# Causal key ranges in the token indexer of a hybrid attention block: steps of four heads by 32 neighbouring queries

## The chip, the cores and the metric

One Trainium2 chip, one program on all 8 of its cores. The metric is the device time of the slowest core, in microseconds. Core c holds the 128 queries c, c + 8, c + 16, ... of the 1,024 tokens ("own" queries, one a partition), and every core has all keys. The cores exchange nothing.

## The reference

One decoder layer over x (1 x 1024 x 2048, float32). The RMS-normalised x goes through one input projection; group A is stick-breaking attention (8 heads x 128), group B sparse attention over the 256 keys that a small indexer picks for each query. Both go through norms, gates and one output projection. The indexer, which the change touches:

```python
q_i = partial_rope(iq.reshape(B, S, 16, 64), positions)
k_i = partial_rope(ik.reshape(B, S, 1, 64), positions)[:, :, 0, :]
w_i = iw * (16 ** -0.5)
...
rel = relu(einsum('btid,bsd->btis', q_i, k_i) * 64 ** -0.5)   # head i, query t, key s
score = einsum('btis,bti->bts', rel, w_i)
score = where(causal[None], score, -inf)                       # key s <= query t
_, sel = top_k(score, 256)
```

## The kernel before

TensorE (PE) multiplies in fp32r with operands split in a high and a low part, so most products are three matmuls. Weights come in units by DMAs that SyncE (SP) issues; each is worked off in pieces: ScalarE (ACT) makes the high part `w_hi` (L895), VectorE (DVE) the low part `w_lo` (L1151), PE multiplies (L1475, L1476, L1478). A ring lets ACT and DVE work four pieces ahead of PE (`SPLIT` = 4). The order on each engine is one list of pieces `WP`, walked with the same index p by all engines; a table says which other work stands at which piece. GpSimd (POOL) issues the stores and some loads.

The stages, by the clock of the profiled execution: products of the joint and own weights; "folds" of the keys' weights (to 304 us); for the eight row blocks of the stick-breaking attention ("rows" 7 to 0, row i has 128 (i + 1) keys), the raw scores, then a sigmoid on ACT, a scan on DVE and weights `share` (to about 398 us); then `stick`, 16 steps k in which PE weighs x with those weights while DVE finds the 256 best keys of each query in 32 rounds of `max` and `match_replace` over `work`; then the sparse heads and the output.

The indexer is laid between the pieces of rows 5 and 4. `q_parts` holds for each of 16 heads the high and low halves of 128 own queries (64 + 64 partitions). For head n, PE multiplies it with `k_hi` and `k_lo` over all 1,024 keys (L1516, L1517: four matmuls of 512 columns) into one of two banks of `rel`; ACT takes the relu (L1011); DVE adds it, times the head's weight `iw[:, n]`, to `work` (L1337), which was loaded with the causal mask (L805). 16 heads stand in five pieces: four in the last piece of row 5, three in each of row 4's four. `ALONE_END` is the last piece of row 4; pieces `ALONE_END + 1` to `+ 16` are rows 3, 2, 1 and 0, four each. A row's block goes DVE `stage` (L1233), POOL's strict mask (L832), ACT's two sigmoids (L1023, L1030), DVE's scan (L1240) and product (L1244). At `ALONE_END + 4` to `+ 7` PE turns the stored weights of rows 7 to 5 (L1645), which SP loads back (L711) once row 4's pieces are done. `SPLIT_X_AT` sets the first two splits of x (`s_x_hi`, `s_x_lo`) at `ALONE_END + 10` and `+ 14`. PE fills in with the first products of `stick` while the last rows are scanned.

## Time and profile before

| | us |
|---|---|
| median of 3 runs | 623.72 (623.13 to 624.01) |
| the profiled execution, its own time | 625.33 |
| its span on the slowest core (3) | 623.5 |
| spans of the 8 cores | 614.6 to 623.5 |
| PE busy | 594.3 (95%) |
| DVE busy | 455.9 (73%) |
| ACT busy | 323.1 (52%) |
| POOL busy | 58.8 (9%) |

The profiled execution took 625.33 us, of which 1.8 us lie around the span; it is 1.6 us above the median of the runs. All times of day in this document ("at 366 us") count from the start of core 3's span. The clock granted to TensorE is 1.00 of full speed in all stretches used here.

### The profile page before, as it was taken

To read this page: it belongs to the slowest core of one execution; us is meant where nothing else is said; L and a number is where in the kernel's file an instruction comes from. 1 tells how busy PE (TensorE), PEld (TensorE's weight loads), DVE (VectorE), ACT (ScalarE), POOL (GpSimd) and SP (SyncE) were. 2 spreads that over 40 slices of the span, in tenths; PEclk is the share of its full clock that TensorE was granted. 3 is DMA by queue.
4 is the path that set the end of the run, shared out by engine and by line. 5 is a ranking of instruction groups with operands and counts; after the bars stand their busy time and mean duration, and the time that the engine had idled before them with its cause. 6 is when DMAs were issued, how large, how long until landed. Compare 5 with 4: busy or idle time off the path is not lost.

```text
span 623.5 us, 8629 instructions; the slowest of 8 cores (614.6 to 623.5 us)
## 1 busy us (share of the span) xinstructions
PE 594.3 (95%) x3201; PEld 505.3 (81%) x3201; DVE 455.9 (73%) x664; ACT 323.1 (52%) x514; POOL 58.8 (9%) x74
## 2 busy tenths in 40 slices
PE   8999999999999999999898999999999999989993
PEld 6888867788777778999787989998988889968772
DVE  4999286777666783652668878679999998487884
ACT  6886375686566672142246647432332133566862
POOL 0100020000000001032010000000020204211000
PEclk8999999999999999999999999999999999999997
DMA  7795589998999999779362156319836662198782
GB/s 249 215 286 182 198 245 298 279 303 251 301 299 296 277 267 292 254 244 266 99 207 71 52 148 212 123 47 251 249 104 188 213 203 82 47 301 295 208 267 67
DMA packets 44281, 131.52 MB, mean 211 GB/s; under 512 B 5056, under 2 KB 13520, under 8 KB 43984
## 3 DMA queue, kind: packets, MB, share of 16 engines
q1 hardware_dynamic: 39776, 116.34, 61.3%
q0 software_dynamic: 4176, 14.50, 6.9%
q8 instruction: 25, 0.41, 0.3%
q10 hardware_dynamic: 288, 0.14, 0.1%
q14 instruction: 16, 0.13, 0.1%
HBM read 117.00 MB, written 13.17 MB: 209 GB/s over the span
## 4 chain that ended last, share of the span: by engine, by line
PE 57%; DVE 17%; DMA 10%; issue 9%; ACT 3%; POOL 1%; SPq 1%; ACTq 0%; POOLq 0%; DVEq 0%
PE acc L1475 7%; PE acc L1476 7%; PE acc L1478 6%; DVE work L1371 3%; PE acc_own L1484 3%; DVE best L1369 3%; PE acc_own L1486 3%; PE acc_own L1485 3%; PE acc L1659 3%; PE acc L1658 3%; PE acc L1657 3%; DVE w_lo L1151 3%; DVE s_x_lo L1358 2%; PE acc_own L1670 2%; DMA keys_other<-proj 2%
## 5 line engine op out<-in xcount | busy, mean ns | idle before, releaser
L1151 DVE TENSOR_TENSOR w_lo<-raw,w_hi 128x512 fp32r<-128x512 f32 x139 | 93.9, 689 | 55.9 <-ACT w_hi L895 55.2
L895 ACT ACTIVATE w_hi<-raw 128x512 fp32r<-128x512 f32 x139 | 86.2, 630 | 66.6 <-PE acc L1478 33.0
L1475 PE MATMUL acc<-y,w_hi 128*128 128x512 f32 (+3 forms) x240 | 86.8, 362 | 3.4 <-DVE w_hi L1148 2.0
L1476 PE MATMUL acc<-y,w_hi 128*128 128x512 f32 (+3 forms) x240 | 85.8, 358 | 0.0
L1478 PE MATMUL acc<-y,w_lo 128*128 128x512 f32 (+3 forms) x208 | 72.9, 350 | 0.0
L1657 PE MATMUL acc<-s_w_hi,s_x_hi 128*128 128x512 f32 (+1 forms) x192 | 67.0, 349 | 2.0 <-DVE s_x_lo L1358 2.0
L1484 PE MATMUL acc_own<-w_hi,own_hi 128*128 128x512 f32 x160 | 65.0, 407 | 1.8 <-DVE w_lo L1151 1.8
L1659 PE MATMUL acc<-s_w_hi,s_x_lo 128*128 128x512 f32 (+1 forms) x192 | 66.5, 347 | 0.0
L1658 PE MATMUL acc<-s_w_lo,s_x_hi 128*128 128x512 f32 (+1 forms) x192 | 66.4, 346 | 0.0
L1485 PE MATMUL acc_own<-w_lo,own_hi 128*128 128x512 f32 x160 | 63.4, 396 | 0.0
L1486 PE MATMUL acc_own<-w_hi,own_lo 128*128 128x512 f32 x160 | 63.3, 396 | 0.0
L1061 ACT ACTIVATE s_u_out<-acc,g 128x1024 f32<-128x1024 f32 x16 | 17.8, 1114 | 77.8 <-PE acc L1659 77.8
L1475 PEld LDWEIGHTS acc<-y,w_hi 128*128 128x128 f32 x240 | 45.6, 190 | 11.4 <-issue 2.8
L1476 PEld LDWEIGHTS acc<-y,w_hi 128*128 128x128 f32 x240 | 45.5, 190 | 6.7
L1478 PEld LDWEIGHTS acc<-y,w_lo 128*128 128x128 f32 x208 | 39.3, 189 | 4.9
L1657 PEld LDWEIGHTS acc<-s_w_hi,s_x_hi 128*128 128x128 f32 x192 | 36.2, 188 | 7.1 <-DVE s_x_lo L1358 2.7
L1484 PEld LDWEIGHTS acc_own<-w_hi,own_hi 128*128 128x128 f32 x160 | 30.1, 188 | 12.4 <-DVE w_lo L1151 5.3
L1658 PEld LDWEIGHTS acc<-s_w_lo,s_x_hi 128*128 128x128 f32 x192 | 36.2, 188 | 4.3
L1659 PEld LDWEIGHTS acc<-s_w_hi,s_x_lo 128*128 128x128 f32 x192 | 36.2, 188 | 4.3
L1369 DVE MAX8 best<-work 128x8 f32<-128x1024 f32 x32 | 39.2, 1225 | 0.6
L1371 DVE MATCH_REPLACE8 work<-best,work 128x1024 f32<-128x1024 f32 x32 | 38.7, 1208 | 0.0
L1486 PEld LDWEIGHTS acc_own<-w_hi,own_lo 128*128 128x128 f32 x160 | 30.1, 188 | 7.3
(346 smaller groups left out, 1207.8 us busy)
## 6 DMA issues: line engine op xcount, KB each, us to landing
raw<-in_w_own SPq DMA_DIRECT2D x54, 512.0 KB, 7.1
raw<-in_w_fold SPq DMA_DIRECT2D x16, 512.0 KB, 6.2
s_x_raw<-in_x_nat SPq DMA_DIRECT2D x16, 512.0 KB, 5.2
s_v_raw<-in_w_sbv SPq DMA_DIRECT2D x16, 512.0 KB, 5.8
raw<-in_w_out SPq DMA_DIRECT2D x16, 512.0 KB, 7.1
a_wo_raw<-in_w_out SPq DMA_DIRECT2D x16, 512.0 KB, 7.8
left<-in_w_own SPq DMA_DIRECT2D x15, 512.0 KB, 6.7
folded<-fold_out POOLq DMA_DIRECT2D x8, 768.0 KB, 7.0
```

The source lines that it names most:

```text
L895: nc.scalar.activation(w_hi[r][:, 0:width], src[:, cols], ACT.Copy).then_inc(hi_made, 1)
L1151: nc.vector.tensor_tensor(w_lo[r][:, 0:width], src[:, cols], w_hi[r][:, 0:width].bitcast(F32), ALU.subtract).then_inc(lo_made, 1)
L1369: nc.vector.max(best[:], work[:]).then_inc(topk_step, 1)
L1475: nc.tensor.matmul(out, w_hi[r][:, cols], high, start=k == 0, stop=False)
L1476: mm = nc.tensor.matmul(out, w_hi[r][:, cols], low, start=False, stop=is_ik(p) and k == KT - 1)
L1478: mm = nc.tensor.matmul(out, w_lo[r][:, cols], high, start=False, stop=k == KT - 1)
L1484: nc.tensor.matmul(out, own_hi[:, k, :], w_hi[r][:, cols], start=k == 0, stop=False)
L1485: nc.tensor.matmul(out, own_hi[:, k, :], w_lo[r][:, cols], start=False, stop=False)
L1486: mm = nc.tensor.matmul(out, own_lo[:, k, :], w_hi[r][:, cols], start=False, stop=k == KT - 1)
L1657: nc.tensor.matmul(out, x_hi[k % 2][:, tile], rows_hi[:, rows], start=j == 0, stop=False)
L1658: nc.tensor.matmul(out, x_hi[k % 2][:, tile], rows_lo[:, rows], start=False, stop=False)
L1659: mm = nc.tensor.matmul(out, x_lo[k % 2][:, tile], rows_hi[:, rows], start=False, stop=j == end - 1)
```

## The change

The 16 steps of the indexer are no longer 16 heads of 128 queries by 1,024 keys. A step (g, i) takes four heads (group g) by the 32 neighbouring own queries of range i, again 128 partitions; those queries lie among the first 256 (i + 1) tokens, so the step covers 256 (i + 1) keys: 1024, 768, 512, 256, four times over. `q_parts` is written in that order, by ACT and DVE, with patterns of 32 elements (4x8x32 in place of 1024). Four sums, one for each range, take the place of `work`: partition 32 h + q holds the sum over the heads of its h, so the four h of a query are still to be added, and they lie in different partitions. POOL therefore stores the four sums to memory (`index_nat`, 1.31 MB), loads the causal mask (0.52 MB, before into `work`, now into `relus[1]`), zeros for keys beyond a range (`blank`, 0.79 MB, into `index_parts`) and then the sums back (1.31 MB) so that query q's four parts stand in one partition. One addition of two parts is on POOL (`join_last_two`), two on DVE (`join_heads`, at `ALONE_END + 8`), one on DVE ahead of the top-k rounds (`join_rest`). The indexer's weights `iw` are moved to the new layout through memory by five small DMAs of POOL, which stand where the causal load stood, with a wait for the first of them ahead of the other four. The first x splits wait for the first join.

```diff
+INDEX_GROUPS = IDX_HEADS // REP
+INDEX_STEPS = [(g_, i_) for g_ in range(INDEX_GROUPS) for i_ in reversed(range(RANGES))]
+IW_MOVED = 16 * (1 + REP)
+SUMS_STORED, SUMS_MOVED = IW_MOVED + 16 * RANGES, IW_MOVED + 2 * 16 * RANGES
+HEADS_JOINED = len(INDEX_STEPS) + 3
+
+
+def index_head(h, g):
+
+    return IDX_HEADS // 2 * (g // 2) + 2 * h + g % 2
...
+JOIN_AT = ALONE_END + 8
...
+            index_parts = alloc(indexed, "index_parts", [P, REP, SEQ])
...
+        few, some = q_idx[:].rearrange("p h d -> p (h d)"), twice[:].rearrange("p h e d -> p (h e d)")
+        index_sums = [few[:, 0:TILE_KEYS], few[:, TILE_KEYS:3 * TILE_KEYS], some[:, 0:3 * TILE_KEYS], work[:]]
+        iw_tiles = own_ang[:, 0:INDEX_GROUPS * RANGES]
...
+        def step_keys(n):
+
+            return TILE_KEYS * (INDEX_STEPS[n][1] + 1)
+
+        def of_tiles(n):
+
+            half = IDX_HEADS // 2
+            return q_parts[:, n * half:(n + 1) * half, :].rearrange("p t (h q) -> p h t q", h=REP)
...
-                elif kind == "keys" and n == 3:
-                    pool.wait_ge(trig_out, 32)
-                    pool.wait_ge(key_step, 4)
-                    pool.dma_start(work[:], a["causal"]).then_inc(causal_in, 16)
+
+            def move_indexer_weights():
+                pool.wait_ge(iw_ready, 1)
+                pool.wait_ge(trig_step, TRIG_STEPS)
+                pool.dma_start(iw_nat, iw[:]).then_inc(moved, 16)
+                pool.wait_ge(moved, 16)
+                for h in range(REP):
+                    dst = iw_tiles[TILE_Q * h:TILE_Q * (h + 1), :].rearrange("q (i g) -> q i g", i=RANGES)
+                    src = iw_nat[:, INDEX_GROUPS * h:INDEX_GROUPS * (h + 1)].rearrange("(i q) g -> q i g", i=RANGES)
+                    pool.dma_start(dst, src).then_inc(moved, 16)
+
+            def store_index_sums():
+
+                pool.wait_ge(head_summed, len(INDEX_STEPS))
+                pool.wait_ge(moved, IW_MOVED)
+                for i in range(RANGES):
+                    pool.dma_start(index_nat[:, bias_cols(i)], index_sums[i]).then_inc(moved, 16)
+                pool.dma_start(relus[1][:], a["causal"]).then_inc(causal_in, 16)
+                for i in range(RANGES - 1):
+                    at = TILE_KEYS * (i + 1)
+                    blank = a["blank"][:, 0:REP * (SEQ - at)].rearrange("q (h n) -> q h n", h=REP)
+                    pool.dma_start(index_parts[TILE_Q * i:TILE_Q * (i + 1), :, at:SEQ], blank).then_inc(causal_in, 16)
+
+            def load_index_sums():
+
+                pool.wait_ge(moved, SUMS_STORED)
+                for i in range(RANGES):
+                    dst = index_parts[TILE_Q * i:TILE_Q * (i + 1), :, 0:TILE_KEYS * (i + 1)]
+                    pool.dma_start(dst, index_nat[:, bias_cols(i)].rearrange("(h q) n -> q h n", h=REP)).then_inc(moved, 16)
+
+            def join_last_two():
+
+                pool.wait_ge(moved, SUMS_MOVED)
+                pool.wait_ge(causal_in, 16 * RANGES)
+                second, third = (index_parts[:, h, :] for h in (2, 3))
+                nc.gpsimd.tensor_tensor(second, second, third, ALU.add).then_inc(ones_set, 1)
...
+                if p == END["fold", FOLDS - 1]:
+                    move_indexer_weights()
+                if p == ALONE_END + 1:
+                    store_index_sums()
+                if p == ALONE_END + 2:
+                    load_index_sums()
+                if p == ALONE_END + 5:
+                    join_last_two()
...
-                    nc.scalar.activation(relus[n % 2][:], rel[n % 2][:].rearrange("p s n -> p (s n)"),
+                    nc.scalar.activation(relus[n % 2][:, 0:step_keys(n)], rel[n % 2][:].rearrange("p s n -> p (s n)")[:, 0:step_keys(n)],
...
             def split_x(k):
-                    act.wait_ge(scored, IDX_HEADS)
-                    act.wait_ge(head_summed, IDX_HEADS)
+                    act.wait_ge(head_summed, len(INDEX_STEPS) + 1)
             def scale_sums(k):
+                else:
+                    act.wait_ge(head_summed, HEADS_JOINED)
...
             def sum_head(n):
+                g_, i = INDEX_STEPS[n]
                 dve.wait_ge(relued, n + 1)
-                if n:
-                    dve.wait_ge(head_summed, n)
-                else:
-                    dve.wait_ge(causal_in, 16)
-                    dve.wait_ge(iw_ready, 1)
-                nc.vector.scalar_tensor_tensor(work[:], relus[n % 2][:], iw[:, n:n + 1], work[:],
-                                               ALU.mult, ALU.add).then_inc(head_summed, 1)
+                if n == 0:
+                    dve.wait_ge(moved, IW_MOVED)
+                    dve.wait_ge(trig_out, 32)
+                total, rel_n = index_sums[i], relus[n % 2][:, 0:step_keys(n)]
+                weight = iw_tiles[:, INDEX_GROUPS * i + g_:INDEX_GROUPS * i + g_ + 1]
+                if g_ == 0:
+                    nc.vector.tensor_scalar(total, rel_n, weight, None, ALU.mult).then_inc(head_summed, 1)
+                    return
+                dve.wait_ge(head_summed, n - RANGES + 1)
+                nc.vector.scalar_tensor_tensor(total, rel_n, weight, total, ALU.mult, ALU.add).then_inc(head_summed, 1)
+
+            def join_heads():
+
+                first, second = (index_parts[:, h, :] for h in (0, 1))
+                dve.wait_ge(moved, SUMS_MOVED)
+                dve.wait_ge(causal_in, 16 * RANGES)
+                nc.vector.tensor_tensor(work[:], first, relus[1][:], ALU.add).then_inc(head_summed, 1)
+                dve.wait_ge(head_summed, len(INDEX_STEPS) + 1)
+                nc.vector.tensor_tensor(work[:], work[:], second, ALU.add).then_inc(head_summed, 1)
+
+            def join_rest():
+
+                dve.wait_ge(ones_set, 4)
+                dve.wait_ge(head_summed, len(INDEX_STEPS) + 2)
+                nc.vector.tensor_tensor(work[:], work[:], index_parts[:, 2, :], ALU.add).then_inc(head_summed, 1)
...
+                if p == JOIN_AT:
+                    join_heads()
...
+            join_rest()
             for k in range(KT):
...
-                    for s in range(SEQ // HALF):
-                        toks = slice(s * HALF, (s + 1) * HALF)
-                        nc.tensor.matmul(rel[n % 2][:, s, :], q_parts[:, n, :], k_hi[:, toks], start=True, stop=False)
-                        mm = nc.tensor.matmul(rel[n % 2][:, s, :], q_parts[:, n, :], k_lo[:, toks], start=False, stop=True)
+                    g_, i = INDEX_STEPS[n]
+                    tile = q_parts[:, RANGES * g_ + i, :]
+                    for s in range(0, step_keys(n), HALF):
+                        toks = slice(s, min(s + HALF, step_keys(n)))
+                        to = rel[n % 2][:, s // HALF, 0:toks.stop - s]
+                        nc.tensor.matmul(to, tile, k_hi[:, toks], start=True, stop=False)
+                        mm = nc.tensor.matmul(to, tile, k_lo[:, toks], start=False, stop=True)
...
+        "blank": np.zeros((TILE_Q, REP * (SEQ - TILE_KEYS)), np.float32),
...
+    iw = iw[:, [index_head(h, g) for h in range(REP) for g in range(INDEX_GROUPS)]]
```

DVE's order where the heads stand. Before, from the first heads on (`L1337` is one head's weighted sum):

```order
L1151 TENSOR_TENSOR w_lo<-raw,w_hi 128x512
L1240 SCALAR_TENSOR_TENSOR left<-left 128x896
L1244 TENSOR_TENSOR share<-share,left 128x895
L1337 SCALAR_TENSOR_TENSOR work<-relus,iw,work 128x1024 x4
L1151 TENSOR_TENSOR w_lo<-raw,w_hi 128x512
L1233 TENSOR_TENSOR stage<-acc,rstd 128x768
L1337 SCALAR_TENSOR_TENSOR work<-relus,iw,work 128x1024 x3
```

The same place of the changed kernel (`work`, `twice` and `q_idx` are the four sums, `own_ang` the moved weights):

```order
L1407 TENSOR_SCALAR work<-relus,own_ang 128x1024
L1407 TENSOR_SCALAR twice<-relus,own_ang 128x768
L1407 TENSOR_SCALAR q_idx<-relus,own_ang 128x512
L1407 TENSOR_SCALAR q_idx<-relus,own_ang 128x256
L1221 TENSOR_TENSOR w_lo<-raw,w_hi 128x512
L1303 TENSOR_TENSOR stage<-acc,rstd 128x768
L1410 SCALAR_TENSOR_TENSOR work<-relus,own_ang,work 128x1024
L1410 SCALAR_TENSOR_TENSOR twice<-relus,own_ang,twice 128x768
L1410 SCALAR_TENSOR_TENSOR q_idx<-relus,own_ang,q_idx 128x512
```

Nothing has moved; the steps have 1024, 768, 512 and 256 columns in turn. DVE's order at piece `ALONE_END + 8`, before; the two `w_lo` in one row are those of the first two pieces of row 0, the next two its last ones:

```order
L1233 TENSOR_TENSOR stage<-acc,rstd 128x384
L1351 SCALAR_TENSOR_TENSOR s_w_lo<-sc,rstd_col,s_w_hi 128x128 x4
L1151 TENSOR_TENSOR w_lo<-raw,w_hi 128x512 x2
L1240 SCALAR_TENSOR_TENSOR left<-left 128x384
L1244 TENSOR_TENSOR s_causal<-s_causal,left 128x383
L1358 TENSOR_TENSOR s_x_lo<-s_x_raw,s_x_hi 128x1024
L1151 TENSOR_TENSOR w_lo<-raw,w_hi 128x512 x2
```

And in the changed kernel:

```order
L1303 TENSOR_TENSOR stage<-acc,rstd 128x384
L1438 SCALAR_TENSOR_TENSOR s_w_lo<-sc,rstd_col,s_w_hi 128x128 x4
L1417 TENSOR_TENSOR work<-index_parts,relus 128x1024
L1419 TENSOR_TENSOR work<-work,index_parts 128x1024
L1221 TENSOR_TENSOR w_lo<-raw,w_hi 128x512 x2
L1310 SCALAR_TENSOR_TENSOR left<-left 128x384
```

Two additions now stand ahead of the `w_lo` of all four pieces of row 0. POOL's order in the changed kernel, from row 4's strict mask to row 2's:

```order
L895 TENSOR_TENSOR stage<-stage,strict 128x128
L849 DMA index_nat<-q_idx 128x256
...
L849 DMA index_nat<-work 128x1024
L850 DMA relus<-in_causal 128x1024
L854 DMA index_parts<-in_blank 32x4x768
...
L861 DMA index_parts<-index_nat 32x4x256
L861 DMA index_parts<-index_nat 32x4x512
L861 DMA index_parts<-index_nat 32x4x768
L861 DMA index_parts<-index_nat 32x4x1024
L895 TENSOR_TENSOR stage<-stage,strict 128x128
```

Before, POOL's last five strict masks (`L832`, rows 4 to 0) stood in a row with nothing between them. Now twelve DMAs, with a wait for the stores ahead of the last four of them, stand between row 4's and row 3's, and the 128x1024 addition of `join_last_two`, with a wait for the loads, between row 3's and row 2's.

## Rows read from the trace of the kernel before

**Rows 1.** The profile page's head: span, then an engine's busy time and instructions.

```profile
span 623.5 us, 8629 instructions; the slowest of 8 cores (614.6 to 623.5 us)
```

**Rows 2.** Windows of core 3: stretch, length, busy us of five engines, clock, DMA share, GB/s.

```profile
331.00:363.30 32.30, 32.24 (x179) 28.95 (x180) 28.65 (x26) 19.72 (x22) 2.56 (x3) 1.00 0.13 47
366.00:382.00 16.00, 16.00 (x90) 14.31 (x89) 10.45 (x19) 9.85 (x20) 0.92 (x2) 1.00 0.99 302
390.00:412.00 22.00, 22.00 (x152) 20.35 (x152) 12.22 (x23) 8.69 (x18) 0.91 (x2) 1.00 0.29 96
```

**Rows 3.** Timeline of PE: start us, duration us, instruction; 256 and 512 columns.

```profile
342.15 0.28 PE L1475 MATMUL acc<-y,w_hi 128*128 128x256 f32 x1
342.27 0.28 PE L1476 MATMUL acc<-y,w_hi 128*128 128x256 f32 x1
...
342.50 0.40 PE L1516 MATMUL acc_own<-k_hi,q_parts 128*128 128x512 f32 x1
342.74 0.39 PE L1517 MATMUL acc_own<-k_lo,q_parts 128*128 128x512 f32 x1
```

**Rows 4.** Groups by line and shape, 304 to 412 us: busy us, mean ns, idle before.

```profile
L1337 DVE SCALAR_TENSOR_TENSOR work<-relus,iw,work 128x1024 f32<-128x1024 f32 x16 | 20.6, 1285 | 3.7 <-ACT relus L1011 3.1
```

**Rows 5.** Waits of PE, 300 to 372 us: total us, times, longest.

```profile
PE acc_own L1516 <- DVE q_parts L1327: 2.6, 1, 2.6
```

**Rows 6.** Timeline of POOL around the indexer, idle before and releaser in brackets.

```profile
311.73 1.36 POOL L832 TENSOR_TENSOR stage<-stage,strict 128x128 f32<-128x128 f32 x1 [6.24 <-DVE stage L1233]
313.04 0.58 POOL L805 DMA_DIRECT2D work<-in_causal  x1
324.94 0.54 POOL L839 DMA_DIRECT2D weights<-share  x1 [11.31 <-DVE share L1244]
...
366.29 0.46 POOL L832 TENSOR_TENSOR stage<-stage,strict 128x128 f32<-128x128 f32 x1 [9.92 <-DVE stage L1233]
376.42 0.46 POOL L832 TENSOR_TENSOR stage<-stage,strict 128x128 f32<-128x128 f32 x1 [9.67 <-DVE stage L1233]
```

**Rows 7.** Timeline of ACT: its first sigmoid of row 3.

```profile
377.88 0.62 ACT L1023 ACTIVATE left<-stage 128x512 f32<-128x512 f32 x1
```

**Rows 8.** SP's issue at 363 us; and the page's DMA issues: KB each, us to landing.

```profile
363.32 1.28 SPq L711 DMA_DIRECT2D s_v_raw<-weights  x3
...
freq<-in_inv_freq POOLq DMA_DIRECT2D x1, 0.5 KB, 7.2
```

**Rows 9.** DMA queues: packets, MB, share of 16 engines; whole span, 366 to 382, 275 to 290 us.

```profile
q0 software_dynamic: 4176, 14.50, 6.9%
...
q1 hardware_dynamic: 2907, 4.81, 98.0%
...
q0 software_dynamic: 647, 2.26, 58.3%
```

**Rows 10.** Timeline of DVE: `w_lo` of row 0's four pieces, and a split of x.

```profile
389.24 0.68 DVE L1151 TENSOR_TENSOR w_lo<-raw,w_hi 128x512 fp32r<-128x512 f32 x1
390.40 0.69 DVE L1151 TENSOR_TENSOR w_lo<-raw,w_hi 128x512 fp32r<-128x512 f32 x1 [0.48 <-ACT w_hi L895]
...
392.46 1.22 DVE L1358 TENSOR_TENSOR s_x_lo<-s_x_raw,s_x_hi 128x1024 fp32r<-128x1024 f32 x1
393.60 1.29 DVE L1151 TENSOR_TENSOR w_lo<-raw,w_hi 128x512 fp32r<-128x512 f32 x2
```

**Rows 11.** Timeline of PE: the first matmuls of row 0's first and third piece.

```profile
392.30 0.22 PE L1475 MATMUL acc<-y,w_hi 128*128 128x128 f32 x1
...
395.23 0.27 PE L1475 MATMUL acc<-y,w_hi 128*128 128x128 f32 x1
```

**Rows 12.** Timeline of POOL and DVE at 451 us.

```profile
451.10 4.58 POOL L859 TENSOR_TENSOR g_silu<-g_silu,g_gate 128x2048 f32<-128x2048 f32 x1 [49.98 <-ACT g_silu L1113]
452.98 3.77 DVE L1358 TENSOR_TENSOR s_x_lo<-s_x_raw,s_x_hi 128x1024 fp32r<-128x1024 f32 x1 [1.85 <-ACT s_x_hi L1055]
```

More of the change, by code:

```diff
@@ L442, in blocks_of, with project @@
     return [(j, i) for j in range(j0, j1)]
-def project(nc, sem, a, own_nat, folded, weights, proj, trig, own_trig, rstd_col, work, best, ident, stage, joint_hi, joint_lo, y, sel_bias, sparse, gates, head, sc, acc_own, lent, attend_with):
+def project(nc, sem, a, own_nat, iw_nat, index_nat, folded, weights, proj, trig, own_trig, rstd_col, work, best, ident, stage, joint_hi, joint_lo, y, sel_bias, sparse, gates, head, sc, acc_own, lent, attend_with):
     with ExitStack() as ctx:
@@ L498, in project @@
             twice = alloc(indexed, "twice", [P, IDX_HEADS // 2, 2, IDX_DIM])
-            q_parts = alloc(indexed, "q_parts", [P, IDX_HEADS, P], F32R)
-            k_lo = alloc(indexed, "k_lo", [P, SEQ], F32R)
-            k_hi = alloc(indexed, "k_hi", [P, SEQ], F32R)
+            with ExitStack() as products:
+                q_parts = alloc(products, "q_parts", [P, IDX_HEADS, P], F32R)
+                k_lo = alloc(products, "k_lo", [P, SEQ], F32R)
+                k_hi = alloc(products, "k_hi", [P, SEQ], F32R)
+            index_parts = alloc(indexed, "index_parts", [P, REP, SEQ])
         x_hi = [sb(f"s_x_hi{r}", [P, SEQ], F32R) for r in range(2)]
@@ L1001, in indexer @@
                     act.wait_ge(fold_stored[1], 16 * FOLDS // 2)
-                    heads = slice(n * IDX_HEADS // 2, (n + 1) * IDX_HEADS // 2)
-                    nc.scalar.activation(q_parts[:, heads, :].rearrange("p h s -> p (h s)"),
-                                         rel[n][:].rearrange("p s n -> p (s n)"), ACT.Copy).then_inc(q_hi_made, 1)
+                    nc.scalar.activation(of_tiles(n), of_heads(n), ACT.Copy).then_inc(q_hi_made, 1)
                 elif kind == "head":
@@ L1322, in split_turned @@
             def split_turned(n):
[L1324 removed]
                 dve.wait_ge(q_hi_made, n + 1)
[L1326 to L1328 removed]
+                low = of_tiles(n)[IDX_DIM:P]
+                nc.vector.tensor_tensor(low, of_heads(n)[IDX_DIM:P], low.bitcast(F32), ALU.subtract).then_inc(q_ready, 1)
@@ L1367, in round_of_eight @@
                 if n == 0:
[L1368 removed]
+                    dve.wait_ge(head_summed, HEADS_JOINED)
                 nc.vector.max(best[:], work[:]).then_inc(topk_step, 1)
@@ L2455, in attend_with @@
             return attend(ctx, nc, sem, a, proj, sel_bias, ident, stage, work, sparse, gates, head, sc, acc_own, lent, out, *between)
-        project(nc, sem, a, own_nat, folded, weights, proj, trig, own_trig, rstd_col, work, best, ident, stage, joint_hi, joint_lo,
+        project(nc, sem, a, own_nat, iw_nat, index_nat, folded, weights, proj, trig, own_trig, rstd_col, work, best, ident, stage, joint_hi, joint_lo,
                 y, sel_bias, sparse, gates, head, sc, acc_own, lent, attend_with)
```

15 lines of the change are left out of this document (7 added, 8 removed).

## The prediction

> **What bounds the kernel now.** I read the page's head first for the span [rows 1], then the windows by stage: PE is busy for 32.24 of the 32.30 us in which the indexer's steps stand among the pieces of rows 5 and 4, and for 22.00 of the 22 us from 390 on [rows 2]. So PE's own work sets the pace there, and whatever is taken off PE in 331 to 363 us is time, unless a wait takes its place. DVE is near it in the first stretch (28.65 of 32.30) and slack in the last (12.22 of 22). The waits of PE show one stall by the indexer, 2.6 us before its first matmul, for the low half of `q_parts` [rows 5]; it ends a chain that starts with a load at 316 us and has nothing to do with the number of columns, so I leave it as it is. The DMA view is what speaks against the change: from 366 to 382 us the engines are full, share 0.99 at 302 GB/s [rows 2], with SP's loads that follow the three `weights` at 363.32 [rows 8]: four units of rows 1 and 0, three chunks of x. The changed kernel puts its own transfers into just this stretch.
>
> **What is removed.** Matmuls of 512 columns start 0.24 us apart (342.50, 342.74), those of 256 columns 0.12 us apart [rows 3]. A group of four heads had 16 of 512 columns, 3.7 us at 0.232 us each (four in 0.93 us). A group of four steps has 8 of 512 (1024: four, 768: two, 512: two) and 4 of 256 (768: two, 256: two): 1.86 + 0.47 = 2.3 us. Four groups: 4 x 1.38 = **5.5 us less PE**. DVE had 16 sums of 1285 ns, 20.6 us [rows 4]; at a mean of 640 of 1024 columns they cost about 13.9 us with the fixed part (0.87 us each), 6.7 us less. DVE then has 28.65 - 6.7 = 22 us of work in a stretch of 26.8 us, so PE stays the bound: where DVE has its lump of scan, product and `w_lo`, PE can be four steps ahead of it (two banks, two relus), with the row's own matmuls between them. The short steps of 256 columns are covered by the same matmuls. The whole 5.5 us arrives at `ALONE_END`.
>
> **What is added early.** The strided `q_parts` copies move as many elements; I take them at no cost. The five small DMAs for `iw` stand on POOL where the causal load stood at 313.04, behind row 7's mask and ahead of row 7's store at 324.94 [rows 6]. That store is on a chain: it frees `share` for ACT's sigmoid of row 6, which stands ahead of the `q_parts` copy that PE's 2.6 us stall waits for. A small DMA of POOL landed after 7.2 us at the slowest [rows 8]: 313.1 + 0.6 + 7.2 = 320.9, four more issues at 0.56 us, 323.1. That is 1.8 us ahead of 324.94: hidden, and each us beyond it would be a us of PE, where two bounds give 0 and about 2 us. DVE needs the weights only at its first sum, ten us later.
>
> **What is added behind the steps.** All times below are those of before less 5.5. POOL's mask of row 4 at 366.29 becomes 360.8 [rows 6], then the first store is issued. Eight DMAs at 0.58 us, then the wait for the stores. POOL has to be back for row 3's mask, at 376.42 - 5.5 = 370.9, which ACT needs at 377.88 - 5.5 = 372.4 [rows 6, 7]. Its queue q0 paid 6.9% of 623.5 us for 14.50 MB, 43.0 us or 2.97 us a MB of all 16 engines, and in 275 to 290 us, where stores and loads into a part of the partitions stood behind one another, 58.3% of 15 us for 2.26 MB, 3.87 us a MB [rows 9]. The stores' 1.31 MB at 2.97, sharing the engines half and half, take 7.8 us: landed at 368.6, four issues, free at 371: hidden. At 3.87 they take 10.1 us, mask of row 3 ends at 373.7, 1.3 us late, of which about 1 us would reach PE through ACT's queue (the splits of the turned weights stand behind it).
>
> Then the loads. The added bytes are 1.31 + 0.52 + 0.79 + 1.31 = 3.93 MB: **11.7 us** of full engines at 2.97, 15.2 at 3.87. I take the lower, since these packets (2.6 KB on average, 1,536 of them) are nearer to q0's mean of 3.5 KB than to anything small; the upper is a rival. SP's own transfers take 0.98 x 16 = 15.7 us for 4.81 MB [rows 9]. The full stretch starts at 366 - 5.5 = 360.5 and would end at 360.5 + 15.7 + 11.7 = 387.9; SP's last two transfers (1.05 MB at 3.27 us a MB, 3.4 us) stand behind POOL's last, so **the sums are back at 384.5**.
>
> **What waits for them.** DVE reaches `join_heads` just before the `w_lo` of row 0's first piece, 389.24 - 5.5 = 383.7 [rows 10]. POOL's addition wants the same loads and goes first. A POOL operation of 128x2048 takes 4.58 us [rows 12], so one of 128x1024 about 2.3; and DVE's `s_x_lo`, 1.22 us alone [rows 10], took 3.77 us beside it [rows 12] and ended 1.1 us after POOL's end: a two-input operation of DVE waits for POOL's whole instruction. So POOL adds 384.5 to 386.8, DVE's two additions (2 x 1.22, the price of a 128x1024 operation with two inputs in memory) end at 389.2, `w_lo` of row 0's first piece at 389.9. PE wants it at 392.30 - 5.5 = 386.8 [rows 11]: **stall of 3.1 us**. What is late next: the third piece's `w_lo`, behind scan, product and `s_x_lo`. From 389.24 to 394.29 are 5.05 us, 0.48 of them idle [rows 10], so it ends 4.6 us after the join, at 393.8; PE reaches that piece 2.9 us after the first (395.23 - 392.30) [rows 11], at 392.8: **1.0 us more**. POOL's mask of row 2, queued behind its addition, is done at 387.3 and ACT's sigmoids at 388.4, before the scan can start. Afterwards DVE has slack, and `join_rest` (1.22 us) fits in a gap of 2.7 us ahead of the third `s_x_lo`.
>
> The Trainium skill, "SBUF — State Buffer", section "SBUF: two separate sides", says that the port pair that GpSimd and VectorE share is an exclusive lock held for a whole instruction, against VectorE operations with two SBUF inputs. By that rule, the trace agrees (3.77 for 1.22 us), and the sum with it is the one above; if the two additions ran side by side instead, 2.3 us of the first stall would go.
>
> **Sum**: -5.5 + 3.1 + 1.0 = **-1.4 us**; on the profiled execution's 625.33 this is 623.9, on the median of 623.72 it is **622.3**. From the first products of `stick` on nothing is tied to anything but PE and DVE, so I let the shift run to the end.
>
> **Rivals.**
>
> *The transfers land earlier.* The Trainium skill, "DMA: Bandwidth & Descriptors", section "Queues, rings and completion order", says that each DMA engine takes a packet from each queue in turn. As a mechanism of this kernel, worked out from rows: POOL's 1,536 packets then pass with as many of SP's 2,907, which are smaller; those cost 15.7 x 1536 / 2907 = 8.3 us, and the sums are back at 361.4 + 11.7 + 8.3 = 381.4. POOL has added by 383.7, DVE's additions end at 386.2, the first piece is in time and the third, at 390.8 against 389.7, costs 1.1 us: -4.4 us, **619.3**. For it: q0's packets are the larger ones. Against it: 302 GB/s already stands at share 0.99, and one slow engine of the 16 holds up a whole transfer.
>
> *The transfers are dearer, and the kernel is slower.* Place: `join_heads` at `ALONE_END + 8`. At 3.87 us a MB the sums are back at 388.0, DVE is through at 392.7, `w_lo` at 393.4: 6.6 + 1.0 - 5.5 = +2.1 us, **625.8**, and with row 3's mask late 1 us more. It decides from sums that are back after 385.9, where stall and gain are equal. For it: the 275 to 290 stretch is the likest one to the new transfers.
>
> The Trainium skill, "SBUF — State Buffer", section "Door 1: The DMA port swizzle", says that a transfer's bandwidth goes with the number of SBUF ports that its partitions reach, and that one of 32 partitions reaches half of them. The 2.10 MB of zeros and sums come in by 32 partitions each; an estimate by that page's 436 GB/s halved is 9.6 us for them in place of 6.2, which is this rival. No row shows a load into 32 partitions by itself.
>
> *No change.* The join comes between the two, sums back at 384.7 to 387.2: within 1.25 us of before.
>
> That the change doesn't shorten PE's work can be left out: the order of the instructions has 256 columns where 512 stood.
>
> **How the numbers follow.** Forecast 0.39 (gain of 1.3 to 3.3 us), early transfers 0.14, no change 0.18, dearer transfers 0.29. Least change is 0.2%, 1.25 us, about what a measurement of this kernel can tell. Faster 0.53, same 0.18, slower 0.29. The range goes from a join that costs almost nothing (-5.3 us, 618.4) to sums back at 388 and mask 3 late (+3.1, 626.8).
>
> **What the profile would show.** PE's stretch of indexer steps shorter by 5.5 us, with no new wait. DMA share near 1 for 27 us from 360 on. DVE idle before its first `index_parts` addition, released by a DMA or by POOL; that addition longer than 1.22 us; PE waiting for `w_lo` twice at row 0's pieces, 4 us in all. Wrong it would be if PE waits for ACT or DVE among the steps, if row 7's store is late (a longer stall at the first step), if POOL comes late to row 3's mask, or if the sums are back before 381 or after 388.

## The result and the profile after

The changed kernel took 634.30 us (632.88 to 635.54, 4 runs) where the kernel before took 623.66 (623.13 to 624.01): ratio 1.0171, 95% interval 1.0142 to 1.0199, **10.7 us slower**, outside the range and on the other side. In some executions of any of these kernels the cores of one die stand at a lower clock and need several per cent more; all times and ratios in this document leave these out, and where a kept trace is of one, a core of the other die is read. The page's head:

```profile
span 633.6 us, 8620 instructions; the slowest of 8 cores (621.5 to 633.6 us)
```

The windows of the slowest core, 3 (columns as in [rows 2]; the first is the steps' stretch, now 25.2 us, the last two are new):

```profile
331.00:356.20 25.20, 25.20 (x158) 23.63 (x157) 20.62 (x25) 14.61 (x22) 1.90 (x3) 1.00 0.16 55
366.00:382.00 16.00, 12.16 (x72) 10.97 (x71) 9.37 (x18) 8.41 (x19) 2.65 (x5) 0.93 1.01 284
390.00:412.00 22.00, 16.23 (x74) 15.18 (x73) 14.15 (x19) 7.03 (x15) 5.68 (x4) 0.65 0.39 147
380.50:386.30 5.80, 5.80 (x21) 5.70 (x22) 2.97 (x7) 1.61 (x5) 0.00 (x0) 0.50 1.05 231
397.20:413.80 16.60, 16.26 (x64) 14.95 (x65) 8.82 (x16) 5.70 (x13) 0.91 (x2) 0.50 0.34 127
```

The steps' stretch is as forecast: PE has no gap in it, DVE works 20.6 us in 25.2. Row 4's mask on POOL starts at 358.51 instead of 366.29 [rows 6], 7.8 us earlier; 1.6 us of it were there at the first step already (the stall of [rows 5] is 0.9 us in this execution). Then it goes wrong. PE's waits from 366 to 412 us (before: one of 0.6 us):

```profile
PE acc L1565 <- DVE w_lo L1221: 5.4, 1, 5.4
PE acc_own L1738 <- DVE s_w_lo L1433: 2.5, 1, 2.5
PE sc L1738 <- DVE s_w_lo L1433: 1.3, 1, 1.3
```

PE's timeline, matmuls of 384 columns ahead of the first stall and behind the second:

```profile
374.13 0.34 PE L1566 MATMUL acc<-y,w_hi 128*128 128x384 f32 x1
374.30 0.34 PE L1568 MATMUL acc<-y,w_lo 128*128 128x384 f32 x1
...
382.04 0.52 PE L1566 MATMUL acc<-y,w_hi 128*128 128x384 f32 x1
382.36 0.52 PE L1568 MATMUL acc<-y,w_lo 128*128 128x384 f32 x1
```

The same matmul started every 0.17 us ahead of the stalls and every 0.32 us behind. The granted clock stands at 0.50, the lower of its two levels (1.2 of 2.4 GHz), for 5.8 us behind the first two waits and for 16.6 us behind the third; before it stood at 1.00 there [rows 2]. At half speed 22.4 us of matmuls are 11.2 us of work. So the account of the slowest core is: steps -5.5, stalls 9.3 - 0.6 = +8.7, clock +11.2; together +14.4, and the last `s_w_lo` (the low part of the last turned weights), 13.0 us later by the clock of a core that was 1.6 us ahead, agrees (406.36 before, 419.38 now). Some 3 us are recovered by the end: from there on PE is idle for 15.0 us where it was 17.2, and the granted clock is 0.99 for 0.98.

What ended the waits. POOL's timeline (answers [rows 6]):

```profile
323.28 0.56 POOL L902 DMA_DIRECT2D weights<-share  x1 [1.61 <-DVE share L1314]
...
371.95 2.17 POOL L861 DMA_DIRECT2D index_parts<-index_nat  x4 [8.46 <-DMA index_nat<-work]
374.14 0.47 POOL L895 TENSOR_TENSOR stage<-stage,strict 128x128 f32<-128x128 f32 x1
391.70 3.38 POOL L868 TENSOR_TENSOR index_parts<-index_parts 128x1024 f32<-128x1024 f32 x1 [17.09 <-DMA index_parts<-index_nat]
395.04 1.43 POOL L895 TENSOR_TENSOR stage<-stage,strict 128x128 f32<-128x128 f32 x1
```

ACT's (answers [rows 7]):

```profile
374.65 0.63 ACT L1092 ACTIVATE left<-stage 128x512 f32<-128x512 f32 x1 [3.79 <-POOL stage L895]
378.81 0.63 ACT L966 ACTIVATE w_hi<-raw 128x512 fp32r<-128x512 f32 x1 [0.60 <-DMA raw<-folded]
392.11 0.63 ACT L966 ACTIVATE w_hi<-raw 128x512 fp32r<-128x512 f32 x1 [5.28 <-DMA raw<-folded]
```

DVE's (answers [rows 10]):

```profile
391.65 1.23 DVE L1417 TENSOR_TENSOR work<-index_parts,relus 128x1024 f32<-128x1024 f32 x1 [3.66 <-DMA index_parts<-index_nat]
392.92 3.25 DVE L1419 TENSOR_TENSOR work<-work,index_parts 128x1024 f32<-128x1024 f32 x1
396.08 0.94 DVE L1221 TENSOR_TENSOR w_lo<-raw,w_hi 128x512 fp32r<-128x512 f32 x1
```

Three things end late at once: POOL comes to row 3's mask only when the stores have landed, and ACT waits 3.79 us for it; the sums are back at 391.65 (the forecast's 384.5, less 1.6 for this core's frame, was 382.9: 8.8 us late), and DVE's second addition, beside POOL's, takes 3.25 us, 2 us more than the first; and ACT waits 5.28 us for a unit of `folded`, one of **SP's own loads**, which the forecast did not have on its list. The DMA view from 357 to 392 us, queues (answers [rows 9]) and issues with the us to landing:

```profile
q1 hardware_dynamic: 2976, 5.13, 56.3%
q0 software_dynamic: 1056, 3.93, 40.1%
...
raw<-folded SPq DMA_DIRECT2D x4, 512.0 KB, 22.1
...
index_parts<-index_nat POOLq DMA_DIRECT2D x1, 512.0 KB, 18.1
```

The same issues of the kernel before, 350 to 400 us:

```profile
raw<-folded SPq DMA_DIRECT2D x4, 512.0 KB, 10.5
```

A unit of `folded` took 22.1 us to land for 10.5. Which of the three matters is what the experiments ask.

### The profile page after: what moved, and what is told of

Its sections match the earlier page's. It is cut to its first block, busy times and chain, and to the rows that moved or that the text cites. A ratio compares the mean times of both kernels' runs of the same rounds, so it can differ in the third digit from the quotient of the medians.

```text
span 633.6 us, 8620 instructions; the slowest of 8 cores (621.5 to 633.6 us)
## 1 busy us (share of the span) xinstructions
PE 597.0 (94%) x3185; PEld 510.3 (81%) x3185; DVE 451.1 (71%) x667; ACT 319.2 (50%) x514; POOL 69.5 (11%) x91
## 4 chain that ended last, share of the span: by engine, by line
PE 51%; DVE 18%; DMA 13%; issue 10%; ACT 3%; POOL 3%; SPq 1%; ACTq 0%; POOLq 0%; DVEq 0%
PE acc L1565 6%; PE acc L1566 6%; PE acc L1568 4%; PE acc_own L1574 4%; PE acc_own L1575 4%; PE acc_own L1576 4%; DVE work L1458 3%; DVE best L1456 3%; DMA index_parts<-index_nat 3%; PE acc L1752 3%; PE acc L1751 3%; PE acc L1750 3%; DVE w_lo L1221 3%; DMA raw<-in_w_kv 2%; DVE s_x_lo L1445 2%
## 5 line engine op out<-in xcount | busy, mean ns | idle before, releaser
L1565 PE MATMUL acc<-y,w_hi 128*128 128x512 f32 (+3 forms) x240 | 89.8, 374 | 12.1 <-DVE w_lo L1221 8.2
L1566 PE MATMUL acc<-y,w_hi 128*128 128x512 f32 (+3 forms) x240 | 88.6, 369 | 0.0
L1568 PE MATMUL acc<-y,w_lo 128*128 128x512 f32 (+3 forms) x208 | 75.8, 364 | 0.0
L1565 PEld LDWEIGHTS acc<-y,w_hi 128*128 128x128 f32 x240 | 48.6, 202 | 19.9 <-issue 11.1
L1566 PEld LDWEIGHTS acc<-y,w_hi 128*128 128x128 f32 x240 | 48.6, 202 | 6.2
L1568 PEld LDWEIGHTS acc<-y,w_lo 128*128 128x128 f32 x208 | 42.3, 203 | 4.7
```

Source lines behind the costliest of these rows:

```text
L1565: nc.tensor.matmul(out, w_hi[r][:, cols], high, start=k == 0, stop=False)
L1566: mm = nc.tensor.matmul(out, w_hi[r][:, cols], low, start=False, stop=is_ik(p) and k == KT - 1)
L1568: mm = nc.tensor.matmul(out, w_lo[r][:, cols], high, start=False, stop=k == KT - 1)
```

## The experiments

Each comes with runs of the kernel before on the same chip (medians 623.9 to 624.2 us), and a ratio is to those. Where a difference in us is given against the kernel before, it is worked out from the ratio.

**The steps alone.** Stores, loads, zeros and additions are dropped, the mask goes into `work` early.

```diff
-                if p == ALONE_END + 1:
-                    store_index_sums()
-                if p == ALONE_END + 2:
-                    load_index_sums()
-                if p == ALONE_END + 5:
-                    join_last_two()
...
-            join_rest()
```

> Only the new steps (four heads by 32 queries), the moved indexer weights and the strided q_parts forms. No store, no load, no blank tile and no addition behind them; the causal mask goes into work early, as in the kernel before. Left out: the bringing together of the four heads' partial sums, so each query's ranking rests on a part of its sums. Theory A (the steps gain 5.5 us, and all of the loss comes from what the transfers delay): 617 to 619 us, with no stall over 1 us of TensorE between 372 and 400 us and the granted clock at 1.00 there. Rival (the steps themselves gain less, because VectorE or ScalarE bounds them): 621 to 624 us.

Measured: 620.85 us, ratio 0.9956 (0.9932 to 0.9981), 2.7 us faster, between the two ranges. No wait of PE over 0.6 us in 356 to 412 us and clock 1.00: nothing is lost there. A length that does not depend on where a core stands when the steps begin is the time from PE's first step to the last `s_w_lo`. It was 75.2 to 75.4 us on six cores before (76.9 on two whose clock was 0.93 in the steps); it is 69.8 to 69.9 us on five cores now (71.3 to 71.4 on three with that clock). That is 5.4 us less, the forecast's 5.5. Over the whole kernel the mean of the eight spans, taken over the runs, falls by 4.7 us (618.5 to 613.7), and the slowest core's time by some 3. In the profiled execution the slowest core (6, 621.6 us) is one whose clock fell elsewhere (0.93 in the first 50 us, 0.94 in 440 to 500). So the steps are worth what was forecast where they stand; why only half of it reaches the slowest core is not shown beyond that.

**The additions without the transfers**, with operands that are on the chip.

```diff
-                dve.wait_ge(moved, SUMS_MOVED)
-                dve.wait_ge(causal_in, 16 * RANGES)
-                nc.vector.tensor_tensor(work[:], first, relus[1][:], ALU.add).then_inc(head_summed, 1)
+                dve.wait_ge(head_summed, len(INDEX_STEPS))
+                nc.vector.tensor_tensor(work[:], work[:], relus[1][:], ALU.add).then_inc(head_summed, 1)
```

> The steps alone, plus the additions at the places where the changed kernel has them: POOL's addition of 1024 columns, VectorE's two behind it and VectorE's third behind the sparse part's setup. Their operands are on the chip already, so they wait for no transfer. Left out: the bringing together of the sums by transfers. Theory A (the additions themselves cost nothing that the end sees): within 1 us of the kernel with the steps alone, 617 to 620 us. Rival E (the additions are what stalls TensorE: VectorE's two and POOL's, which slow each other): 621 us or more, with TensorE waiting for VectorE by 2 us or more at 385 to 400 us.

Measured: 621.08 us, 0.9962 (0.9938 to 0.9986), against 0.9956 without them: within 1 us of the steps alone, though above 617 to 620. PE waits nowhere longer than 0.6 us in 356 to 412 us. The stretch from the first step to the last `s_w_lo` is 70.8 to 70.9 us on seven cores, 1 us longer than with the steps alone, and the time at the end shows nothing that can be told. Theory E is out.

**Row 3's mask first.** The loads are issued two pieces later.

```diff
-                if p == ALONE_END + 2:
+                if p == ALONE_END + 4:
                     load_index_sums()
```

> The changed kernel, with the loads of the sums issued by POOL two pieces later, behind the mask of row 3 instead of ahead of it. Theory A (the first stall of TensorE, 3.8 us at 377 to 383 us, is POOL's wait for the stores ahead of row 3's mask, and some 2.9 us of half clock follow it): the first stall falls to about 0.6 us, the half clock at 382 to 386 us is gone, the second stall at 397 us stays: 627 to 630 us. Rival B (the stalls come from SyncE's own loads, which are late in the full queues whatever POOL does): 633 to 635 us. Rival C (the gain is given back in full at the second stall, because the sums' return does not depend on it): 633 to 635 us as well, but with the first stall gone and the second one longer by 5 us or so.

Measured: 635.12 us, 1.0179 (1.0123 to 1.0235), no better than the change as it was; theory A's range is missed. On six cores the first stall is gone (0.6 us left), but PE comes to the second place earlier and waits there for the rest, 6.6 to 8.7 us (3.2 to 6.6 on all cores of the changed kernel), which is rival C's picture. Core 5:

```profile
PE acc L1565 <- DVE w_lo L1221: 8.7, 1, 8.7
```

On cores 3 and 7 the first stall did not go, which is rival B's. POOL's mask is in time and ACT waits all the same, now for the unit of `folded` (slowest core, 7):

```profile
370.15 0.46 POOL L895 TENSOR_TENSOR stage<-stage,strict 128x128 f32<-128x128 f32 x1 [5.82 <-DVE stage L1303]
...
376.70 0.63 ACT L966 ACTIVATE w_hi<-raw 128x512 fp32r<-128x512 f32 x1 [6.20 <-DMA raw<-folded]
```

In the profile after, the releaser named for the first stall was POOL; SP's load was nearly as late behind it (0.60 us more). Taking the named one away bares the other, or moves the wait to the next place.

**The traffic, and nobody in this stretch who waits for the loaded sums.** The steps alone plus all the transfers, the loads behind row 3's mask; the first split of x waits for the stores, the second for the loads.

```diff
+                if p == ALONE_END + 1:
+                    store_index_sums()
+                if p == ALONE_END + 4:
+                    load_index_sums()
```

> The steps alone, plus every transfer of the changed kernel (four stores, mask, three blanks, and the four loads behind row 3's mask), but no addition and nobody in the hot stretch who waits for the sums; only the second x tile and later users of the memory do. Left out: the bringing together of the sums. Theory B (the added bytes make SyncE's own loads of the folded pieces late, and that by itself stalls TensorE): ScalarE waits 4 us or more for a folded piece, TensorE stalls 3 us or more and a stretch at half clock follows: 628 to 636 us. Rival (the cost lies in DVE's and POOL's waits for the returning sums): as the kernel with the steps alone, 619 to 623 us.

Measured: 633.0 us (two runs), ratio 1.0145 (1.0114 to 1.0176), 9 us slower than before. Theory B holds: on core 3 ACT waits 8.68 us for `folded`, and PE 5.8 us for the piece made from it. ACT's timeline, then PE's waits:

```profile
391.43 0.63 ACT L970 ACTIVATE w_hi<-raw 128x512 fp32r<-128x512 f32 x1 [8.68 <-DMA raw<-folded]
```

```profile
PE acc L1573 <- DVE w_lo L1228: 5.8, 1, 5.8
```

**The additions later, the transfers where they were.** `join_heads` four pieces on, POOL's addition moved to DVE behind the last weights.

```diff
-JOIN_AT = ALONE_END + 8
+JOIN_AT = ALONE_END + 12
...
-                if p == ALONE_END + 5:
-                    join_last_two()
```

> The changed kernel with its transfers where they were, and only the additions moved four pieces on, all on VectorE. Theory B (SyncE's own loads, late in the full engines, stall TensorE whoever adds when): 630 to 636 us, as the changed kernel. Rival (the wait of VectorE and POOL for the sums is what costs): 620 to 625 us.

Measured: 630.69 us, 1.0105 (1.0079 to 1.0130), inside theory B's range. ACT still waits 6.38 us for `folded` (slowest core, 7). Against before the change lost 10.7 us and this loses 6.5, so the waits for the sums were worth 4.1 us (give or take 2.4, by the two intervals); the larger rest, 9.3 us over the steps alone, stays with the traffic. That rest is not SP's loads alone: the stores still stand ahead of row 3's mask, and on all eight cores PE waits 2.2 to 2.6 us at the turned weights, the place of the first stall, on four of them 0.7 to 3.1 us more (ACT waits 3.64 us for POOL's mask on core 2, and 6.30 us for a unit of `folded` on core 0). On cores 4 and 7 it waits 3.9 and 3.5 us for the piece of `folded` too.

```profile
390.98 0.63 ACT L957 ACTIVATE w_hi<-raw 128x512 fp32r<-128x512 f32 x1 [6.38 <-DMA raw<-folded]
```

**A pause, no traffic.** The steps alone, and six additions on DVE at `ALONE_END + 8`.

```diff
+                if p == JOIN_AT:
+                    for _ in range(6):
+                        nc.vector.tensor_tensor(relus[1][:], relus[1][:], relus[0][:], ALU.add).then_inc(head_summed, 1)
```

> The steps alone, with no added byte, and six additions of 1024 columns on VectorE (7.3 us by the 1.22 us of one) in row 2's and row 0's pieces, where the changed kernel joins. They hold back the low parts that TensorE needs. Left out: the bringing together of the sums. It measures what an idle stretch of TensorE costs when the DMA engines are quiet. Theory A: TensorE stalls 2 to 5 us, the granted clock then stands at 0.50 for several us, and the time is 5 to 12 us over the kernel with the steps alone (621 us): 626 to 633 us, more than the stall itself. Rival D (the clock in the changed kernel fell with the traffic, not with the idle time): the clock stays at 1.00 and the time grows by the stall alone, 623 to 626 us.

**The same pause, filled.** 22 matmuls that nobody reads, ahead of the piece that stalls.

```diff
+                if p == ALONE_END + 13:
+                    fill(11, 22)
...
+            def fill(turn_no, count):
+                pe.wait_ge(w_lo_made, turn_no - TR + 1)
+                for _ in range(count):
+                    nc.tensor.matmul(tr[turn_no % TR][:, 0:HALF], y_hi[0][:, 0, 0:P], y_hi[0][:, 0, :], start=True, stop=True)
```

> The kernel with the pause (six additions on VectorE, no transfer; TensorE stalled 5.2 us on every core, 632.1 us), with 22 matmuls of 512 columns added ahead of the piece that stalls, whose results nobody reads, some 5.2 us by 0.235 us each. Left out as before: the bringing together of the sums. Theory A (half clock follows idle time): the waits end at the same instant, but the granted clock stays at 1.00, and the time falls by the 6 to 7 us that the clock took: 625 to 627 us. Rival D: clock and time as with the pause, 632 us or more.

Measured: 632.14 us (1.0132, 1.0109 to 1.0156) with the pause, 626.37 us (1.0033, 1.0010 to 1.0056) with it filled. The windows of core 0 of the first and core 1 of the second; the pause lies in the first row of each, DMA is idle in it:

```profile
386.00:392.20 6.20, 1.04 (x9) 0.86 (x9) 6.03 (x7) 0.77 (x1) 0.00 (x0) 0.91 0.00 0
392.20:406.00 13.80, 13.79 (x58) 13.22 (x59) 8.60 (x16) 4.28 (x11) 0.92 (x2) 0.50 0.38 118
```

```profile
386.00:392.20 6.20, 6.08 (x33) 4.85 (x31) 6.03 (x8) 2.10 (x3) 0.00 (x0) 1.00 0.00 0
392.20:406.00 13.80, 13.27 (x84) 11.86 (x84) 8.05 (x18) 3.95 (x11) 0.92 (x2) 1.00 0.42 153
```

This settles the clock. In 13.8 us PE starts 58 matmuls behind an idle pause and 84 behind a filled one. The stall is 5.2 us on all eight cores. Against 620.9 for the steps alone, the filled pause costs 5.5 us and the idle one 11.3, so the clock took 5.8 us at the end of the kernel (give or take 2), **as much again as the stall**. In the stretch itself, where the cores hardly differ, the difference is sharper:

| kernel | from the first step to the last `s_w_lo`, us |
|---|---|
| before | 75.2 to 76.9 |
| the steps alone | 69.8 to 71.4 |
| the pause, filled | 75.9 to 76.0 on seven cores, 77.5 on one |
| the pause, idle | 81.8 to 83.0 |
| the change | 83.9 to 90.0 (core 3) |

The idle pause is 5.8 to 7.1 us dearer there than the filled one on its seven cores. The traffic has no part in it: DMA is idle in both pauses and near equal behind them (share 0.38 and 0.42). Here the trace agrees with the Trainium skill, "TensorE: Matmul & The Clock Gate", section "Part 1: The HAM clock gate", by which a gate lets half the pulses through once PE has been idle.

**The changed kernel, filled.** The same in the changed kernel, 14 and 24 matmuls at its two stalls.

```diff
+                if p == ALONE_END + 13:
+                    fill(11, 24)
...
+                if p == ALONE_END + 7:
+                    fill(7, 14)
```

> The changed kernel with matmuls added whose results nobody reads: 14 ahead of the turn at the first stall and 24 ahead of the piece at the second, placed so that TensorE works where it otherwise waits. Nothing else is changed, so the waits end when they did. Theory A (the idle stretches are followed by half clock, which costs about 11 us): the granted clock stays near 1.00 in 382 to 386 and 398 to 414 us, and the time falls to 624 to 629 us although work is added. Rival D (the clock falls for another reason, such as the load on the chip or the full queues): 634 to 638 us with the clock at 0.5 in the same stretches.

Measured: 633.56 us, 1.0156 (1.0105 to 1.0207), out of theory A's range and not clear of the time without. The waits differ from core to core, and a fixed filler fits some. Cores 1, 3, 5 and 6 kept clock 1.00 from 366 to 414 us, and from the first step to the last `s_w_lo` they need 79.4 to 81.2 us, less than any core of the changed kernel; the other four need 82.6 to 88.5. Core 1's span is 619.5 us (625.1 without the filler); core 0, the slowest, still waited 1.3 us behind the filler and had 0.70 in 398 to 410. So the half clock of the changed kernel also follows its stalls, but the slowest core did not get it back here. The view of the cores, two of eight:

```profile
core 0: 631.2 us, clock 0.981
core 1: 619.5 us, clock 0.997
```

**The exchange moved.** All transfers behind row 3's mask, zeros by one POOL memset (2.67 us, POOL is idle there), DVE's additions at `ALONE_END + 12` and behind the last weights, none on POOL.

```diff
-                if p == ALONE_END + 1:
-                    store_index_sums()
-                if p == ALONE_END + 2:
-                    load_index_sums()
-                if p == ALONE_END + 5:
-                    join_last_two()
+                if p == ALONE_END + 1:
+                    clear_beyond()
+                if p == ALONE_END + 5:
+                    store_index_sums()
+                    load_index_sums()
...
+                nc.gpsimd.memset(index_parts[:, :, TILE_KEYS:SEQ], 0.0).then_inc(ones_set, 1)
```

> The changed kernel's computation whole, with the exchange moved: the blanks are one memset on POOL, the stores, the mask and then the loads are issued behind row 3's mask, when SyncE's own loads are nearly through; VectorE adds two parts four pieces later than before and the other two behind the last weights; POOL adds nothing. Bytes on POOL's queue 3.1 MB instead of 3.9. If the placing of the traffic is what cost (theories A and B): SyncE's folded pieces land as before, no stall over 1 us and clock 1.00 through 372 to 412 us: 619 to 623 us, faster than both kernels. If the amount is what counts, wherever it is put, or the late additions hold the top-k rounds: 624 to 630 us.

Measured: **619.04 us**, 0.9924 (0.9902 to 0.9945): 4.8 us faster than before, and 2.4% faster than the change as it was, by the two ratios. The window of the slowest core (1) has PE busy and the clock at 1.00 again, and its DMA view from 350 to 400 us has `folded` landing in 7.9 us:

```profile
390.00:412.00 22.00, 21.54 (x135) 19.24 (x134) 17.47 (x27) 7.98 (x15) 0.92 (x2) 1.00 0.37 122
```

```profile
raw<-folded SPq DMA_DIRECT2D x4, 512.0 KB, 7.9
```

The sums are back just behind the place where DVE wants them (timelines of POOL and DVE):

```profile
382.04 2.21 POOL L862 DMA_DIRECT2D index_parts<-index_nat  x4 [7.58 <-DMA index_nat<-work]
393.20 1.23 DVE L1411 TENSOR_TENSOR work<-index_parts,relus 128x1024 f32<-128x1024 f32 x1 [1.91 <-DMA index_parts<-index_nat]
```

**The same with the zeros by transfers**, 3.93 MB again.

```diff
-                    clear_beyond()
...
+                    pool.dma_start(index_parts[TILE_Q * i:TILE_Q * (i + 1), :, at:SEQ], blank).then_inc(causal_in, 16)
```

> The changed kernel with all of its transfers, blanks included and with the same bytes, issued behind row 3's mask, and all four parts added by VectorE at the late places. Against the kernel with the late exchange only the blanks differ: three transfers of 0.8 MB instead of a memset. If the place of the traffic decides: 619 to 623 us. If the amount decides: 626 us or more, with the sums back so late (by some 3 us more) that VectorE's additions hold the second x tile or row 1's low parts.

Measured: 626.71 us, 1.0038 (1.0016 to 1.0059), by the amount's range and not the place's. Against the kernel with only the additions late (630.69) the place alone is worth 4 us; the 0.8 MB are worth another 7. No SP load is late now; the sums are: DVE waits 6.53 us for them, and PE behind it between 0.8 and 5.4 us by core.

```profile
399.49 1.23 DVE L1407 TENSOR_TENSOR work<-index_parts,relus 128x1024 f32<-128x1024 f32 x1 [6.53 <-DMA index_parts<-index_nat]
```

**The mask early.** The kernel with the exchange moved, the 0.5 MB of the mask ahead of the memset.

```diff
+                pool.dma_start(relus[1][:], a["causal"]).then_inc(causal_in, 16)
                 nc.gpsimd.memset(index_parts[:, :, TILE_KEYS:SEQ], 0.0).then_inc(ones_set, 1)
```

> The kernel with the late exchange (619.7 us), but the causal mask, 0.5 MB, goes in right behind the last step instead of between stores and loads. The late part is 0.5 MB shorter, so the sums are back some 1.5 us earlier and VectorE's wait of 1.9 us for them goes; against that 0.5 MB more stand ahead of SyncE's loads. 618 to 621 us; if the early mask delays a folded piece, 623 us or more with a stall of TensorE at 375 to 390 us.

Measured: 618.91 us, 0.9924 (0.9900 to 0.9948): in range, and no gain over the one before.

**From SBUF to SBUF.** Sixteen transfers in place of four stores and four loads.

```diff
+                        dst = index_parts[TILE_Q * i:TILE_Q * (i + 1), h, 0:TILE_KEYS * (i + 1)]
+                        pool.dma_start(dst, index_sums[i][TILE_Q * h:TILE_Q * (h + 1)]).then_inc(moved, 16)
```

> As the kernel with the late exchange, but the sums go from SBUF to SBUF in sixteen transfers without the way through memory, so 1.8 MB on POOL's queue instead of 3.1, and no wait of POOL for stores; against that 17 issues of 0.54 us each on POOL, 9.2 us, between row 3's mask and row 2's. Theories A and B: 619 to 623 us, within 1 us of the kernel with the late exchange. Rival (POOL's issues push row 2's mask back, so ScalarE and TensorE wait there): 624 to 630 us, with ScalarE idle for POOL's mask.

Measured: 619.40 us, 0.9926 (0.9901 to 0.9951). Seven cores have no wait over 0.6 us (606.1 to 615.7 us); on core 0 the last transfer lands late, DVE's first split of x waits 3.82 us for it, PE 2.9 us, and its clock falls to 0.50 behind that: 621.0 us.

```profile
388.09 1.23 DVE L1435 TENSOR_TENSOR s_x_lo<-s_x_raw,s_x_hi 128x1024 fp32r<-128x1024 f32 x1 [3.82 <-DMA index_parts<-q_idx]
```

## Why the prediction was wrong

- **PE's steps, -5.5 us: right.** The steps alone shorten the stretch by 5.4 us, with no new wait and PE full. DVE's work in them, forecast at 22 us, is 20.6.
- **The early moves, hidden: right.** They cost no time: row 7's store is issued at 323.28, as soon as DVE has the product. The wait for the first move was 5.35 us, within the 7.2 taken.
- **The stores landed at 368.6, row 3's mask hidden: wrong.** They landed at 371.95, in this core's frame 5 us behind the forecast. The first step that failed is the share: the sum had the stores take the engines half and half with SP's loads, but though they were issued on time (the first at 359.15), from 359 to 366 us POOL's queue had 9.0% of them and SP's 78.7%. The experiment with the mask first shows that the mask alone decided nothing: the wait moved on.

```profile
q1 hardware_dynamic: 759, 1.52, 78.7%
q0 software_dynamic: 76, 0.26, 9.0%
```

- **"The sums are back at 384.5": wrong by 8.8 us.** Behind the late stores a price was mis-sized too. 11.7 us of full engines for 3.93 MB became 40.1% of 35 us, 14.0 us, and SP's 5.13 MB cost 19.7 us where 3.27 us a MB [rows 9] gives 16.8. The 14.0 us are 3.56 us a MB on the whole, between the forecast's 2.97 and the rival's 3.87, and they divide: from 359 to 372 us, stores and mask, 1.81 MB at 36.4% or 2.6 us a MB; from 372 to 391.7, mostly zeros and sums, 2.12 MB at 47.2% or 4.4. Even the upper price of 3.87 was too low for the loads into 32 partitions: in the kernel with the exchange moved, from 384 to 390 us, they have the engines nearly to themselves, and take 89.6% of 6 us for 1.13 MB, **4.76 us a MB**, against 3.21 for SP's own in 356 to 378 us of the same run (73.6% of 22 us for 5.04 MB). By it the 2.10 MB of zeros and sums are 10.0 us. The Trainium skill, "SBUF — State Buffer", section "Door 1: The DMA port swizzle", gave an estimate of 9.6 us for them; the trace agrees (9.3 us from 372 on), and I had put it on the rival. The DMA queues of those two stretches:

```profile
q0 software_dynamic: 293, 1.13, 89.6%
...
q1 hardware_dynamic: 2974, 5.04, 73.6%
```

- **The list of what waits for the transfers was short.** It had the sums and row 3's mask. It didn't have SP's own loads, which share the 16 engines: the forecast put POOL's bytes between SP's and asked only when POOL's were through. The units of `folded` for rows 1 and 0 had landed 10.5 us after issue, and 22.1 was too late for ACT, which waited 5.28 us for one. The traffic alone, with nobody in the stretch waiting for the loaded sums, makes the kernel slower by 1.45%.
- **"Stall of 3.1 us ... 1.0 us more", each counted at its length: wrong.** The last step that failed, and the largest in us. A stall of PE is followed by a stretch at half clock; the pause without traffic costs 5.2 us of stall and about 6 us of clock. In the changed kernel it is 8.7 and some 11. The prediction used the clock of 1.00 of the rows of before and never asked what a stall does to it.
- **The additions**: 3.25 us of DVE beside 3.38 us of POOL (2.3 forecast): DVE's second addition ends 1.1 us behind POOL's, as in [rows 12], so the mechanism holds; but DVE's first ran beside POOL's start in 1.23 us, where the forecast had both behind it. Without the transfers they cost 1 us of the stretch and nothing at the end, so they are no cause.
- **The rival** "the transfers are dearer" had the right sign and the right place, with the sums at 388.0 for the 391.65 + 1.6 that came; it priced them at 625.8, because it too left out SP's loads and the clock.

Open: how the 4.76 us a MB splits between the 32 partitions, the queue and the way through memory was not measured by itself; why POOL's queue had so small a share from 359 to 366 us, and why SP's own transfers become dearer beside POOL's, is not shown.

## What to carry to other kernels

When a change puts bytes into a stretch where the DMA share is already near 1, list every load that lands in it, not only the new ones, with the time each has to spare, and then look for a stretch with room: the same bytes, with the additions late in both, lost 6.5 us in one place and 2.4 us in the next. Bytes that one engine can make (zeros) should not travel: without them the later place gained 4.8 us. Where PE is the bound, price a stall of several us at twice its length or somewhat more.

## What the runs showed of the hardware

- **A stall of TensorE costs twice.** On core 0 of the kernel with the pause: 5.2 us idle, then 13.8 us with a granted clock of 0.50 while it worked without a gap; in the changed kernel 16.6 us at 0.50 behind 5.4 us. Matmuls of 128 columns then start 0.21 us apart instead of 0.11. Work that nobody needs, done in the pause, gave 5.8 us back.
- **The cores differ outside the stretch that was changed.** The kernel with the steps alone took between 607.2 and 621.6 us on the eight cores, with the same instructions. Three cores reach the first step at 324.3 to 325.5 us and five at 329.5 to 330.7, and the three are the fastest at the end (607.2 to 609.4 us). The granted clock also dipped on some (0.93, 0.94 over a stretch) and not on others.
- **Loads into 32 partitions at 4.76 us a MB of all engines** (1.13 MB in 6 us at a share of 0.90), against 3.21 for SP's loads of the same run and 2.97 for the mean of POOL's queue before [rows 9].
